# Folding the pool map into its input weights, and another order of loads, norms and pieces in a two-layer encoder

## The edit

The four groups' maps of the pool path are multiplied into its input weights on TensorE (32 matmuls of 128 columns a layer, from a transposed copy of those weights that the host lays out), so the mix matmuls and one eviction per band go. The second band matmul is cut to the 16 tokens and 16 rows that are not zero. Layer 1's key weights get a place that is free during the FFN and are loaded in it, as are its pool weights. In layer 0 the projections of a tile come between the norms, and the band constants are loaded last. The early pieces are spread over blocks 1 to 7, but for the queries of tiles 3 and 4, which go into block 8; gate slab 1 is loaded with slab 0.

```diff
-KW0, VW0 = 25216, 29312
+KW0, VW0 = V0 + 9 * 512, 29312
...
         early = []
-        for i in (1, 2, 3, 4):
-            if i > 1:
-                early += [(1.73 * share(i), ('k', i, m)) for m in range(4)]
-                if i == 4 or self.l > 0:
-                    early += [(1.73 * share(i), ('q', i, m)) for m in range(4)]
-            if i > 1 or self.l > 0:
+        for i in (1, 2):
+            if i == 2 and self.l > 0:
+                early += [(1.73 * share(i), (kind, i, m)) for kind in ('k', 'q') for m in range(4)]
+            if i == 2 or self.l > 0:
                 early += [(1.73, ('v', kb, None)) for kb in tile_kbs(i)]
+        for i in (3, 4):
+            early += [(1.73 * share(i), (kind, i, m)) for kind in ('k', 'q') for m in range(4)]
+        for i in (3, 4):
+            early += [(1.73, ('v', kb, None)) for kb in tile_kbs(i)]
+        early += [(1.73, ('u', kb, None)) for kb in tile_kbs(0)]
         for i in range(5):
-            early += [(1.73, ('u', kb, None)) for kb in tile_kbs(i)]
-            t = 0.5 * share(i)
-            early += [(t, ('band', i, 0)), (t, ('band', i, 1)), (t / 2, ('mix', i, 0)), (t, ('band', i, 2)),
-                      (t / 2, ('mix', i, 1)), (t, ('band', i, 3)), (t / 2, ('mix', i, 2)), (t / 2, ('mix', i, 3))]
-        spread(of(1, 9), early)
+            ahead = [(1.73, ('u', kb, None)) for kb in (tile_kbs(i + 1) if i < 4 else [])]
+            for g in range(4):
+                if g < len(ahead) and g < 3:
+                    early.append(ahead[g])
+                early.append((0.5 * share(i), ('band', i, g)))
+            early += ahead[3:]
+        queries = [f for f in early if f[1][0] == 'q' and f[1][1] > 2]
+        spread(of(1, 8), [f for f in early if f not in queries])
+        spread(of(8, 9)[:8], queries)
...
+                if kind == 'u':
+                    pe.wait_ge(act_done, ('fold', l, 7))
+                else:
+                    pe.wait_ge(wu_in[3], ('v', l))
...
-                    if kb == 1:
-                        ins = e.matmul(PS(b, c0, c0 + nk), lhsT=U(0, g * 128, g * 128 + 128, 16),
-                                       rhs=CST[0:16, gb + 272:gb + 400], start=False, stop=True,
-                                       skip_group_check=True)
-                    else:
-                        ins = e.matmul(PS(b, c0, c0 + nk), lhsT=U(kb - 1, g * 128, g * 128 + 128, 128),
-                                       rhs=CST[:, gb + 128:gb + 256], start=False, stop=True,
-                                       skip_group_check=True)
+                    gp = gb + (272 if kb == 1 else 128) + 112
+                    ins = e.matmul(PS(b, c0 + 112, c0 + 128), lhsT=U(kb - 1, g * 128, g * 128 + 128, 16),
+                                   rhs=CST[0:16, gp:gp + 16], start=False, stop=True, skip_group_check=True)
                 ins.then_inc(*mm_done.event(('band', l, i, g)))
-                freed_by[b] = (act_done, ('d', l, i, g))
-
-            def mix(l, i, g, b):
-                N = tokens(tt(l, i))
+                freed_by[b] = (act_done, ('a', l, i, g))
+
+            def folded(l, kc):
+                pe.wait_ge(wu_in[2], ('u', l))
                 pe.wait_ge(pmx_in, l)
-                pe.wait_ge(act_done, ('d', l, i, g))
-                bank(b)
-                e.matmul(PS(b, 0, N), lhsT=PMX[:, g * 128:(g + 1) * 128], rhs=Dif(g, N),
-                         start=True, stop=True).then_inc(*mm_done.event(('mix', l, i, g)))
-                freed_by[b] = (act_done, ('a', l, i, g))
+                b = next_bank(('fold', l, kc))
+                for g in range(4):
+                    o_ = WUT0 + g * 1024 + kc * 128
+                    ins = e.matmul(PS(b, g * 128, g * 128 + 128), lhsT=FB[:, o_:o_ + 128],
+                                   rhs=PMX[:, g * 128:g * 128 + 128], start=True, stop=True, skip_group_check=True)
+                ins.then_inc(*mm_done.event(('fold', l, kc)))
+                freed_by[b] = (act_done, ('fold', l, kc))
...
-                for m in range(4):
-                    proj_fm(l, 0, m, 'q')
-                for m in range(4):
-                    proj_fm(l, 0, m, 'k')
+                    norm_sums(0, 0, 'n0')
+                    for m in range(4):
+                        proj_fm(0, 0, m, 'q')
+                    norm_sums(0, 1, 'n0')
+                    for m in range(4):
+                        proj_fm(0, 0, m, 'k')
+                    for m in range(4):
+                        proj_fm(0, 1, m, 'q')
+                    norm_sums(0, 2, 'n0')
+                    for m in range(4):
+                        proj_fm(0, 1, m, 'k')
+                    for kb in tile_kbs(0):
+                        proj_tok(0, kb, 'v')
+                    norm_sums(0, 3, 'n0')
+                    for kb in tile_kbs(1):
+                        proj_tok(0, kb, 'v')
+                    for m in range(4):
+                        proj_fm(0, 2, m, 'q')
+                    for kc in range(8):
+                        folded(0, kc)
+                    norm_sums(0, 4, 'n0')
+                    for m in range(4):
+                        proj_fm(0, 2, m, 'k')
+                else:
+                    for m in range(4):
+                        proj_fm(l, 0, m, 'q')
+                    for m in range(4):
+                        proj_fm(l, 0, m, 'k')
+                    norm_sums(l - 1, 4, ('n2', l - 1))
+                    for kc in range(8):
+                        folded(l, kc)
+                    for m in range(4):
+                        proj_fm(l, 1, m, 'q')
+                    for m in range(4):
+                        proj_fm(l, 1, m, 'k')
+                    for kb in tile_kbs(0):
+                        proj_tok(l, kb, 'v')
                 if l == 0:
-                    first_norm(2)
-                else:
-                    norm_sums(l - 1, 4, ('n2', l - 1))
-                for m in range(4):
-                    proj_fm(l, 1, m, 'q')
-                for m in range(4):
-                    proj_fm(l, 1, m, 'k')
-                if l == 0:
-                    first_norm(3)
-                    for m in range(4):
-                        proj_fm(l, 2, m, 'q')
-                for kb in tile_kbs(0):
-                    proj_tok(l, kb, 'v')
-                if l == 0:
-                    first_norm(4)
-                    for kb in tile_kbs(1):
-                        proj_tok(l, kb, 'v')
-                    for m in range(4):
-                        proj_fm(l, 3, m, 'q')
+                    pe.wait_ge(cst_in, 'all')
...
-                if kb >= 6:
-                    act.wait_ge(mm_done, ('band', l, tile_of(kb - 5), 3))
+                if kb >= 8:
+                    act.wait_ge(mm_done, ('band', l, tile_of(kb - 7), 3))
...
+            def folded(l, kc):
+                b = home['fold', l, kc]
+                act.wait_ge(mm_done, ('fold', l, kc))
+                e.copy(out=WB[:, 4096 + kc * 512:4608 + kc * 512],
+                       in_=PS(b, 0, 512)).then_inc(*act_done.event(('fold', l, kc)))
...
+                    first_squares(0)
                     first_norm(0)
+                    first_squares(1)
+                    for m in range(4):
+                        proj_q(0, 0, m)
...
+                dve.wait_ge(act_done, ('fold', l, 7))
...
-            def load_pmx(l):
+            def load_pool_weights(l):
+
+                e.dma_start(out=FB[:, WUT0:WUT0 + 4096].rearrange("p (g k) -> p g k", k=1024),
+                            in_=wuT_d[l].rearrange("(g c) k -> c g k", c=128)).then_inc(*wu_in[2].event(('u', l), 16))
                 if l > 0:
...
-                slabs = {plan.unit_of['q', 4, 3]: [0], plan.unit_of['u', 16, None] - 2: [1]}
+                slabs = {plan.unit_of['q', 4, 3]: [0, 1]}
...
-            e.dma_start(out=CST[:, 576:576 + NBAND], in_=cst_d[:, 576:NCST]).then_inc(*cst_in.event('all', 16))
             for l in range(DEPTH):
                 if l > 0:
                     pool.wait_ge(mm_done, ('out', l - 1, 4, 7))
                 load_in_slab(l, 0, WB[:, 0:4096], 0, 'q')
+                load_in_slab(l, 512, MIX[:, KW0:KW0 + 4096], 1, 'k')
                 if l > 0:
+                    load_pool_weights(l)
                     pool.wait_ge(mm_done, ('fo', l - 1, 5, 4, 7))
-                load_in_slab(l, 512, MIX[:, KW0:KW0 + 4096], 1, 'k')
                 load_in_slab(l, 1024, MIX[:, VW0:VW0 + 4096], 3, 'v')
-                load_in_slab(l, 1536, WB[:, 4096:8192], 2, 'u')
-                load_pmx(l)
-                if l > 0:
+                if l == 0:
+                    load_pool_weights(l)
+                    e.dma_start(out=CST[:, 576:576 + NBAND], in_=cst_d[:, 576:NCST]).then_inc(*cst_in.event('all', 16))
+                else:
...
-                        sp.wait_ge(mm_done, ('mix', l, 4, 3))
+                        sp.wait_ge(mm_done, ('band', l, 4, 3))
```

(103 more changed lines are left out.)

## The computation

```python
def pool_mixer(u, mix, scale):            # windows 2, 4, 8, 16, one per group of 128 channels
    ...
    diff = (pooled - uf.reshape(b, l, N_POOL_GROUPS, POOL_GROUP_DIM)).astype(u.dtype)
    mixed = jnp.einsum('blgc,gcd->blgd', diff, mix)
    return mixed.reshape(b, l, POOL_WIDTH) * scale

def hybrid_layer(x, ...):
    h = rms_norm(x, norm1_g)
    q, k, v, u, gate_pre = jnp.split(h @ w_in, ...)      # 512, 512, 512, 512, 2048 columns
    g_pool, g_sb = jnp.split(jax.nn.sigmoid(gate_pre + b_gate), 2, axis=-1)
    a = pool_mixer(u, pool_mix, pool_scale)
    s = stick_breaking_attention(q, k, v)                # 8 heads of 64, 128-query blocks, strictly causal
    x = x + (g_pool * (a @ w_branch_pool) + g_sb * (s @ w_branch_sb)) @ w_out
    gt, up = jnp.split(rms_norm(x, norm2_g) @ w_ffn_in, 2, axis=-1)
    return x + (jax.nn.silu(gt) * up) @ w_ffn_out        # d_ff 2816
# 2064 tokens (16 meta and 2048), d_model 1024, 2 layers, then a final rms_norm
```

## Where the time went without the edit

| what | value |
|---|---|
| times of three runs | 2207.07, 2354.94, 2514.96 us |
| the profiled execution: time, span of its slowest core | 2210.04 us, 2208.5 us |
| busy share PE, DVE, ACT, POOL | 90%, 57%, 38%, 30% |
| the chain by engine | PE 73%, DMA 7%, DVE 7%, issue 6%, ACT 4% |
| 0 to 55 us: PE busy, DMA share, GB/s | 24.42 us, 1.02, 207 |
| PE L392 (sums of the first norms) waits for ACT L742, in all | 35.2 us |
| PE L404 waits for DMA MIX<-w_in, in layer 1 | 11.7 us, once |
| PE L453 (mix) waits for ACT in layer 0 | 3.9 us |

### Its profile

The page is one execution under the profiler, slowest core; times in us unless marked ns, Lnnn a source line. Parts: engine busy times, 40 slices in busy tenths (PEclk is TensorE's granted clock), DMA queues, the critical chain, the costliest instruction groups (busy, mean ns, idle before and its releaser), DMA issues.

```text
span 2208.5 us, 36917 instructions; the slowest of 8 cores (2173.4 to 2208.5 us)
## 1 busy us (share of the span) xinstructions
PE 1979.4 (90%) x13015; PEld 1063.0 (48%) x13144; DVE 1258.1 (57%) x1417; ACT 830.5 (38%) x1411; POOL 658.8 (30%) x435
## 2 busy tenths in 40 slices
PE   4788798978698999999979988899979799999997
PEld 2344354434555555554634434454454465565563
DVE  2355488969466344344545546889956544344355
ACT  3455555646332111111535565555642211111144
POOL 1055377757320000000003535777752000000000
PEclk9899899989799999999999998999979899999999
DMA  9144489997890330340244536989879033033012
GB/s 207 36 74 80 87 136 165 155 123 137 178 177 1 58 58 1 58 77 1 77 116 72 81 59 115 159 150 166 160 152 219 5 58 47 12 58 43 15 49 105
DMA packets 390290, 205.81 MB, mean 93 GB/s; under 512 B 300128, under 2 KB 368864, under 8 KB 390112
## 3 DMA queue, kind: packets, MB, share of 16 engines
q1 hardware_dynamic: 339696, 127.84, 28.4%
q0 software_dynamic: 50416, 75.60, 22.6%
HBM read 182.85 MB, written 23.10 MB: 93 GB/s over the span
## 4 chain that ended last, share of the span: by engine, by line
PE 73%; DMA 7%; DVE 7%; issue 6%; ACT 4%; SPq 2%; POOL 1%; DVEq 0%; ACTq 0%; POOLq 0%; another core or an unknown queue 0%
PE psb L631 27%; PE psb L646 14%; PE psb L416 5%; PE psb L404 5%; DVE X L993 4%; PE psb L527 3%; PE psb L548 3%; PE psb L497 3%; PE psb L615 3%; PE psb L470 3%; PE psb L534 2%; DMA X<-xT 2%; SPq L1278 2%; DMA MIX<-w_ffn_out 2%; PE psb L557 1%
## 5 line engine op out<-in xcount | busy, mean ns | idle before, releaser
L993 DVE TENSOR_TENSOR_SCAN X<-X,psb 128x656 f32<-128x656 f32 (+16 forms) x264 | 619.3, 2374 | 171.5 <-ACT X L804 171.3
L631 PE MATMUL psb<-H,MIX 128*128 128x512 bf16 (+3 forms) x3476 | 623.5, 338 | 10.7 <-DMA MIX<-w_ffn_out 8.4
L1148 POOL TENSOR_TENSOR X<-X 128x272 bf16<-128x272 f32 (+16 forms) x198 | 389.2, 1969 | 346.0 <-DVE X L993 243.0
L631 PEld LDWEIGHTS psb<-H,MIX 128*128 128x128 bf16 x3520 | 345.5, 98 | 277.0 <-issue 9.6
L868 ACT ACTIVATE FB<-psb 128x384 f32<-128x384 f32 (+3 forms) x220 | 112.3, 513 | 695.4 <-PE psb L631 673.6
L1034 DVE TENSOR_TENSOR MIX<-FB,psb 128x384 bf16<-128x384 f32 (+3 forms) x220 | 127.9, 582 | 421.5 <-PE psb L631 413.7
L646 PE MATMUL psb<-MIX 128*128 128x384 bf16 (+3 forms) x1748 | 316.2, 339 | 12.9 <-DVE MIX L1034 12.3
L804 ACT ACTIVATE X<-psb 128x800 f32<-128x800 f32 (+10 forms) x356 | 289.9, 833 | 88.9 <-PE psb L470 45.2
L1046 DVE TENSOR_TENSOR X<-X,psb 128x384 f32<-128x384 f32 (+3 forms) x480 | 273.4, 582 | 49.9 <-PE psb L646 32.2
L646 PEld LDWEIGHTS psb<-MIX 128*128 128x128 bf16 x1760 | 173.1, 98 | 148.5 <-issue 14.0
L1178 POOL DMA_DIRECT2D MIX<-w_ffn_in x24 | 21.3, 889 | 669.2 <-PE psb L646 662.4
(11 more groups left out here) (104 smaller groups left out, 1548.2 us busy)
## 6 DMA issues: line engine op xcount, KB each, us to landing
WB<-w_gates POOLq DMA_DIRECT2D x32, 768.0 KB, 8.2
MIX<-w_ffn_in POOLq DMA_DIRECT2D x20, 1024.0 KB, 15.6
MIX<-w_ffn_out POOLq DMA_DIRECT2D x10, 1024.0 KB, 21.8
X<-xT SPq DMA_DIRECT2D x4, 2048.0 KB, 32.3
X<-xT SPq DMA_DIRECT2D x4, 1536.0 KB, 24.8
WB<-w_in POOLq DMA_DIRECT2D x4, 1024.0 KB, 26.1
MIX<-w_in POOLq DMA_DIRECT2D x4, 1024.0 KB, 27.4
WB<-w_out POOLq DMA_DIRECT2D x4, 1024.0 KB, 13.1
```

Of the source, the lines that this page charges most:

```text
L631: ins = e.matmul(PS(b[gu], 0, t1 - t0), lhsT=MIX[:, o_:o_ + 128], rhs=H(kc, t0, t1), start=kc == 0, stop=kc == 7)
L993: e.tensor_tensor_scan(out=left, data0=left, data1=PS(7, 0, 1, 0, nq).to_broadcast([nq, n]), initial=1.0, op0=ALU.mult, op1=ALU.add).then_ ...
L1148: e.tensor_tensor(out=weights(u, hh, nq)[:, 0:n], in0=stick(u, nq)[:, hh, 0:n], in1=stick(u, nq)[:, hh, 1:n + 1], op=ALU.subtract).then_in ...
```

## Timing with the edit

The kernel now needs 1.7% less time.

The changed kernel takes 2164.98 to 2171.64 us where the one before takes 2203.5 to 2207.07 us. The ratio is 0.9827, 95% interval 0.9805 to 0.9849: 38 us less (0.0173 times 2206).

A forecast was written before the change was run, and what follows sets the result against it. TensorE sets the end; where changed, input loads, a weight load, TensorE with the pieces, and block 8's hand-over bind in turn. 8 + 12 + 9 + 12 = 41 us from 2208 gives 2167; predicted 2168 us, range 2143 to 2192.

The forecast's parts named there:

- Start of layer 0: Layer 0 before attention: projecting tile 0 before tile 1's norm, and one norm sum, start attention about 8 us earlier.
- Start of layer 1: Layer 1 before attention: the 14.4 us for key weights go, TensorE waiting 11.7 of them; counted as 12 us.
- Pool path: Mixes, their waits and part of the second band matmul go, the fold adds matmuls: net 4 to 5 us a layer, 9 in all.
- Block 8: Weight turn waits there for the last mix; ending those pieces in block 7 gains 6 us a layer, 12 in all.
- The way to a slower kernel, 2225 us: Blocks 1 to 7 grow, block 8 runs at VectorE's pace, gate slabs delay block 9, folds await weights; slower: 0.03.

## Looking back

### Why the total of 2168 us came out, and which of its terms were wrong

The kernel became 38 us faster (ratio 0.9827), against a forecast of 41 us from the profiled 2208. That the total came out is luck in part: the two starts were forecast well, but the term for block 8 failed and those of the pool path missed in opposite ways.

**The main cause.** The largest single gain is the fold of the pool map: put alone into the kernel before, it took the time to 0.9886 of it, 25 us less, give or take 14; by the stages of the trace it is 25.2. The early load of layer 1's key weights is next: with only that load put back behind the FFN, the changed kernel took 0.9908 of the time before and not 0.9827, 18 us more, give or take 8, and layer 1's start was 41.6 us and not 28.3. Layer 0's start adds 9.5 us (100.2 to 90.7 us in the traces; no run undid it). Two parts of the change work against these: the cut band matmul loses 18 us, give or take 8, and ending the pieces with block 7, together with the earlier second gate slab, some 10, give or take 9. By stages the whole closes: the fold alone shortens the two stages of the pieces by 28.4 us, the new order less the loss in block 8 by another 6.9, the cut lengthens them by 16.5; that leaves 18.8, and with 9.5 and 10.0 us at the two starts it makes the 38.

**Start of layer 0, forecast 8 us: the size held, at 9.5; the reason in part.** The forecast had TensorE free sooner by projecting one tile before the next one's norm. TensorE was free much sooner, at 79.6 us and not 97.9, and then stood 9.5 us behind VectorE, which had the last tile's scaling (77.1 us on) and 5 us of clearing buffers left, and a table load of ScalarE. This scaling started at 77.1 us and not at 85.3, and on that the gain hangs in these traces. The forecast had named the bytes to land and ScalarE's evictions as limits, not VectorE's share; which part of the new order brought the scaling forward no run separates.

**Start of layer 1, forecast 12 us: held.** The stage went from 38.3 to 28.3 us, though the fold came into it; with the late load 13.3 us came back.

**Pool path, forecast 9 us net in two layers: the removal and the cut were both mis-sized, the cut with the wrong sign.** Taking the mixes away was counted as 10.5 us a layer; it is worth 14.4 and 14.0, as each mix had also put a hand-over with ScalarE ahead of the next band and the next projection: those waits fell from 10.3 to 4.2 us in layer 0, and the mixes' own 6.5 us come on top, 12.6 in all; the rest is not assigned. The fold was counted as 4.6 us of matmuls, and the forecast's net of 4 to 5 us takes off another 4 us or so for the fold's own waits, for which it gave no row: the terms it wrote down give 8.9. With the fold alone the starts grew by 1.3 and 1.9 us, matmuls and waits together. The 4.6 us were busy time over count, 0.145 us each; the starts of the fold's matmuls lie 0.056 us apart. By the same error the second band matmul seemed to hold 8.7 us a layer of which 3 could be had, where its starts give 60 times 0.056, 3.4 us in all.

And the cut took time instead of giving it. A pair of band matmuls started every 0.11 us before and every 0.27 us with the 16-row, 16-column second half; that is 0.16 us more in each of the 120 pairs that had 128 rows before, 19 us. With the whole second matmul back and nothing else, the pair started every 0.11 us again and the ratio was 0.9744 in place of 0.9827, 18 us less. With 16 columns and all 128 rows a pair started every 0.08 us and the ratio was 0.9739. So the loss comes with the change of rows, 128 to 16 and back at each matmul, and not with the narrow output. The trace of the kernel before had it too: in the one block where the second matmul already had 16 rows, with all 128 columns, a pair took 0.32 us. And two 16-row matmuls in a row start 0.04 us apart, so it is the alternation and not the small matmul that is dear. The Trainium skill, TensorEngine Tiling (Array Packing), Key Properties, says that a change of the tiling mode, in difference to a change of the tile, drains the engine, and lists the row tilings as 128, 64 and 32 rows. If 16 rows count as another mode than 128, the runs agree: 0.16 us more a pair while the rows alternate, none while they don't.

**Block 8, forecast 12 us gained: wrong, and the step that failed.** The forecast took the hole in TensorE's work, 13.7 busy of 20 us at a granted 0.66, for the price of the weight turn's wait on the last mix, and held that it would go if the pieces ended sooner. The hole stayed (10.9 busy of 20 us, 0.66 again), now in front of the first gate, whose weights could be asked for only behind the last query: 13.1 us of wait in the two layers, 7.7 of them in layer 0. With the pieces back on blocks 1 to 8, and the second gate slab loaded later again, the kernel was faster, 0.9781 against 0.9827, although TensorE's wait for transposes came back; the stages up to the gates were 3.0 us shorter in each layer. Nor is the late issue the whole of it: with the slabs asked for one unit sooner the kernel took 0.9834, and TensorE waited 10.3 us for a transpose and GpSimd 9.0 instead. In the changed kernel's window of 20 us that holds layer 0's hole, 0.98 of the DMA engines' time is busy. My reading, not tested by a run of its own, is that the 1.5 MB of gate weights and the transposes compete for them, and that block 8 has too few pieces left to cover the one or the other.

**The way to a slower kernel, 2225 us, did not come about,** but a part of it did: it had both gate slabs, issued behind the last query, hold up block 9. TensorE's idle time in that window of 20 us went from 6.3 to 9.1 us in layer 0 and from 5.9 to 6.7 in layer 1, so this cost a few us and not tens. The folds did not wait for weights.

Open: whether the place of the pieces or the later gate slab makes the kernel with both put back faster, and what the new order of the pieces gives by itself. With the whole band matmul the changed kernel's two stages are 4.5 and 2.4 us shorter than with the fold alone (154.7 and 160.5 against 159.2 and 162.9), which holds the order's gain less the loss in block 8.

### What to carry to other kernels

Cut a matmul's columns, but keep its rows like its neighbours': with 16 columns and all 128 rows, 112 of them times zeros, a pair of band matmuls took 0.08 us and not 0.11; with 16 rows it took 0.27. Look whether your own trace has the form that you plan: here it held eight such pairs. Price short matmuls by the distance of their starts, not by busy time over count, which was 2.6 times too high here. When a wait is taken from a chain, ask which transfer is next in that place and what work is left to cover it; and when two parts of a change can be run apart, run them apart: this one would have been 18 us better without one of its savings.

### What the runs showed of the hardware

A 128x16 matmul between 128x128 ones took 0.03 us from its start to the next start, a 128x128 one 0.056. A 16-row, 16-column matmul between 128-row ones started 0.16 us behind its predecessor, and its successor 0.11 us behind it; with 16 rows and 128 columns both distances were 0.16. A 16-row one behind a 16-row one started 0.04 us behind it. The Trainium skill, TensorEngine Tiling (Array Packing), Instruction Overhead, says that each matmul has an overhead of about 60 cycles on trn2, and that one of 1 column takes as long as one of 60. At a granted 1.00 (2.4 GHz) 60 cycles are 0.025 us, an estimate from that figure, and the measured 0.03 us of the 16-column matmul agrees.

Ending one wait on a DMA brought another: 7.7 us for gate weights became 10.3 us for a transpose when the weights were asked for two subtractions of GpSimd sooner.
